# Order of the early loads and place of the x transposes in a hybrid decoder layer

### What is the reference?

```python
D_MODEL = 2048; BATCH = 4; SEQ = 2048; DEC_BATCH = 128; DEC_SEQ = 8
N_HEADS = 8; DK = 128; DV = 256; D_FF = 5632

def layer(x, pos, pool_buf, ret_state, conv_buf, ...):
    h = rmsnorm(x, g_pre_mix)
    proj = jnp.einsum('bld,dn->bln', h, w_in)
    u_pool, q, k, v, g_ret, g_a, g_r = jnp.split(proj, ...)
    a = pool_mix(jnp.concatenate([pool_buf, u_pool], axis=1), pos, w_pool, pool_scale)
    q = rotary(q.reshape(B, L, N_HEADS, DK), pos)
    k = rotary(k.reshape(B, L, N_HEADS, DK), pos) * (DK ** -0.5)
    # o_n = sum_{m<=n} gamma^(n-m) (q_n.k_m) v_m, and the state R that is left behind
    o, R = retention(q, k, v, ret_state)
    ...                                   # group norm of o, silu gate -> r
    m = jax.nn.sigmoid(g_a) * a + jax.nn.sigmoid(g_r) * r
    x1 = x + rmsnorm(jnp.einsum('bld,de->ble', m, w_out), g_post_mix)
    ...                                   # h2 = rmsnorm(x1); up, causal conv, gelu gate, down
    return x1 + rmsnorm(f, g_post_ffn), new_pool, R, new_conv
```

### What does the change do?

The seven loads of `htok` and the two halves of k keep their order. The first 32 columns of the constants (the gains) are loaded alone; the rest of them and the first rotary tables wait for the first `htok` tile. The rotary tables lie by partition, so that a partition's rows are read in one piece (3,584 bytes for `cs0`, 5,120 for `cst`; 512 bytes a tile before). The three first f32 tiles are issued before `cst`, once the third of the four k weight loads has landed. The u weights are issued behind the first q and k weights. No x tile is turned during k's second half: all ten are turned in the M stage, and ScalarE norms two of them, instead of four, before it.

```diff
-TA_AFTER_K = {4: 0, 6: 1}
-TA_AFTER_M = {1: 2, 3: 3, 5: 4, 7: 5, 9: 6, 11: 7, 13: 8, 14: 9}
+TA_AFTER_M = {1: 0, 3: 1, 5: 2, 6: 3, 8: 4, 9: 5, 11: 6, 12: 7, 14: 8, 15: 9}
...
-    cs_in = din("cs", [17, 128, 128])
+    cs_in = din("cs", [128, 17 * 128])
...
             for t in range(7):                      # TensorE
                 k_proj(1, t)
-                if t in TA_AFTER_K:
-                    transpose_x(7 + TA_AFTER_K[t])
...
-            w.wait_ge(d_tab, "all")                 # ScalarE
             square(0)
             square(1)
+            w.wait_ge(d_tab, "all")
...
             for t in range(7):
-                if t in (0, 2, 4):
-                    norm_a(7 + t // 2)
+                if t in (3, 5):
+                    norm_a(7 + t // 4)
                 weigh(1, t)
-                if t in (1, 3, 5):
-                    norm_b(7 + t // 2)
-            norm_a(10)
-            norm_b(10)
+                if t in (4, 6):
+                    norm_b(6 + t // 3)
...
-            w.wait_ge(d_tab, "all")                 # VectorE
+            w.wait_ge(d_gt, "all")
             evict_x(0)
             evict_x(1)
+            w.wait_ge(d_tab, "all")
...
             for t in range(7):
                 rotary0(1, t)
-                if t in (1, 3, 5):
-                    root(7 + t // 2)
-                if t in TA_AFTER_K:
-                    evict_x(7 + TA_AFTER_K[t])
-            root(10)
+                if t in (4, 6):
+                    root(6 + t // 3)
...
-            load_u(0)                               # GpSimd
             load_qk(0, 0)
             load_qk(0, 1)
+            load_u(0)
...
-            e.dma_start(out=tab, in_=tab_in)        # SyncE
-            e.dma_start(out=cs0, in_=cs_in[0:7].rearrange("t p c -> p t c"))
-            w.wait_ge(d_ht[4], "all")
-            e.dma_start(out=cst[:, 0, :], in_=cs_in[16])
-            e.dma_start(out=cst[:, 1:10, :], in_=cs_in[7:16].rearrange("t p c -> p t c"))
-            for idx in range(7, 17):
+            e.dma_start(out=tab[:, 0:32], in_=tab_in[:, 0:32])
+            w.wait_ge(d_ht[0], "all")
+            e.dma_start(out=tab[:, 32:520], in_=tab_in[:, 32:520])
+            e.dma_start(out=cs0, in_=cs_in[:, 0:896].rearrange("p (t c) -> p t c", t=7))
+            w.wait_ge(d_wk[1][0], "all")
+            load_x(7)
+            load_x(8)
+            load_x(9)
+            e.dma_start(out=cst, in_=cs_in[:, 896:2176].rearrange("p (t c) -> p t c", t=10))
+            for idx in range(10, 17):
                 load_x(idx)
...
+                if hp == 0:                         # SyncE, ahead of the retention states
+                    w.wait_ge(p_tr, 16)
                 for s in range(5):
                     load_state(hp, s)
```

More of the change, by code:

```diff
@@ L283, in build_program @@
             "a_gl", "a_dn"))
-        d_tab, d_ident, d_cs0, d_cs, d_band, d_wpool, d_u, d_nr, d_np, d_sc0, d_sc, d_nc, d_misc, d_gb, d_yc = map(S, (
-            "d_tab", "d_ident", "d_cs0", "d_cs", "d_band", "d_wpool", "d_u", "d_nr", "d_np", "d_sc0", "d_sc", "d_nc", "d_misc",
+        d_gt, d_tab, d_ident, d_cs0, d_cs, d_band, d_wpool, d_u, d_nr, d_np, d_sc0, d_sc, d_nc, d_misc, d_gb, d_yc = map(S, (
+            "d_gt", "d_tab", "d_ident", "d_cs0", "d_cs", "d_band", "d_wpool", "d_u", "d_nr", "d_np", "d_sc0", "d_sc", "d_nc", "d_misc",
             "d_gb", "d_yc"))
@@ L309, in build_program @@
                   v_rot, v_st, v_gn, v_uo, v_m, v_b, v_h2, v_cv, v_dn, a_nrm, a_kp, a_M, a_v, a_u, a_kpp, a_T, a_st, a_gn,
-                  a_z, a_cast, a_sg, a_b, a_cv, a_gl, a_dn, d_tab, d_ident, d_cs0, d_cs, d_band, d_wpool, d_u, d_nr,
+                  a_z, a_cast, a_sg, a_b, a_cv, a_gl, a_dn, d_gt, d_tab, d_ident, d_cs0, d_cs, d_band, d_wpool, d_u, d_nr,
                   d_np, d_sc0, d_sc, d_nc, d_misc, d_gb, d_yc] + d_x + d_ht + d_wk[0] + d_wk[1] + d_qk + d_v + d_g + d_mask + d_st + d_sto
@@ L1414, in load_x @@
                 e.dma_start(out=xf[idx % 3], in_=xsrc(LOOP[idx - 7])).then_inc(d_x[idx % 3].h, d_x[idx % 3].up(idx, 16))
-            e.dma_start(out=tab, in_=tab_in).then_inc(d_tab.h, d_tab.up("all", 16))
-            e.dma_start(out=cs0, in_=cs_in[0:7].rearrange("t p c -> p t c")).then_inc(d_cs0.h, d_cs0.up("all", 16))
-            w.wait_ge(d_ht[4], "all")
-            e.dma_start(out=cst[:, 0, :], in_=cs_in[16]).then_inc(d_cs.h, d_cs.up(None, 16))
-            e.dma_start(out=cst[:, 1:10, :], in_=cs_in[7:16].rearrange("t p c -> p t c")).then_inc(
+            e.dma_start(out=tab[:, 0:32], in_=tab_in[:, 0:32]).then_inc(d_gt.h, d_gt.up("all", 16))
+            w.wait_ge(d_ht[0], "all")
+            e.dma_start(out=tab[:, 32:520], in_=tab_in[:, 32:520]).then_inc(d_tab.h, d_tab.up("all", 16))
+            e.dma_start(out=cs0, in_=cs_in[:, 0:896].rearrange("p (t c) -> p t c", t=7)).then_inc(
+                d_cs0.h, d_cs0.up("all", 16))
+            w.wait_ge(d_wk[1][0], "all")
+            load_x(7)
+            load_x(8)
+            load_x(9)
+            e.dma_start(out=cst, in_=cs_in[:, 896:2176].rearrange("p (t c) -> p t c", t=10)).then_inc(
                 d_cs.h, d_cs.up("all", 16))
-            for idx in range(7, 17):
+            for idx in range(10, 17):
                 load_x(idx)
@@ L1677 @@
         pos_all = np.maximum(pos_all, 0)
-        cs = np.stack([_cs_table(pos_all[t * 128:(t + 1) * 128]) for t in range(16)]
-                      + [_cs_table(16384 + (np.arange(128) % 8))], axis=0)
+        cs = [_cs_table(pos_all[t * 128:(t + 1) * 128]) for t in range(16)]
+        cs = np.concatenate(cs[:7] + [_cs_table(16384 + (np.arange(128) % 8))] + cs[7:], axis=1)
         if half not in band_cache:
@@ L1692 @@
             "wk": wk, "wqk": wqk, "wv": wv, "wu": wu, "wg": wg, "wp": wp, "wo": wo, "wup": wup, "wdn": wdn,
-            "gvec": gvec, "tab": tab, "ident": ident, "masks": masks, "cs": cs, "bands": bands, "bandh": bandh,
+            "gvec": gvec, "tab": tab, "ident": ident, "masks": masks, "cs": np.ascontiguousarray(cs), "bands": bands, "bandh": bandh,
         })
```

### What does the profiler show before the change?

How to read it: one execution, slowest core, us unless ns; L and a number is a source line. 1 busy time by engine, 2 the same in 40 slices (tenths; PEclk the granted TensorE clock), 3 DMA queues, 4 the chain that set the end, 5 groups by cost and what they waited for, 6 DMA issues and landing times.

```text
span 2185.1 us, 33746 instructions; the slowest of 8 cores (2177.4 to 2185.1 us)
## 1 busy us (share of the span) xinstructions
PE 2113.9 (97%) x12672; PEld 1187.7 (54%) x12672; DVE 921.6 (42%) x1689; ACT 816.5 (37%) x1679; POOL 106.1 (5%) x204
## 2 busy tenths in 40 slices
PE   5699999999999999999999999999999999999998
PEld 3356565556555665554445666666666665444443
DVE  4554533553255335432655554545454543000023
ACT  2563431452144215511435555555555553000010
POOL 1000010001000100010000000000000001001000
PEclk9899999999999999999999999999999999999999
DMA  9757482639253835485866343435343436937289
GB/s 156 178 138 154 91 141 36 140 83 151 40 133 76 139 61 130 74 136 117 214 190 135 58 78 59 78 59 78 59 78 58 76 60 124 168 73 135 54 226 299
DMA packets 101532, 247.56 MB, mean 113 GB/s; under 512 B 26342, under 2 KB 64354, under 8 KB 87402
## 3 DMA queue, kind: packets, MB, share of 16 engines
q0 software_dynamic: 28800, 133.95, 39.5%
q1 hardware_dynamic: 69980, 102.01, 16.5%
q10 hardware_dynamic: 2592, 9.44, 1.2%
HBM read 328.68 MB, written 46.35 MB: 172 GB/s over the span
## 4 chain that ended last, share of the span: by engine, by line
PE 83%; DMA 8%; ACT 4%; DVE 3%; issue 2%; DVEq 0%; POOL 0%; SPq 0%; ACTq 0%; POOLq 0%
PE ps L700 31%; PE ps L626 17%; PE ps L716 13%; PE ps L494 6%; PE ps L679 4%; PE ps L503 3%; PE ps L485 3%; DMA arena<-xall 2%; DMA arena<-xs 2%; PE ps L468 1%; DMA arena<-x1d 1%; DMA y_main<-arena 1%; ACT arena L799 1%; DVE arena L1051 1%; DMA arena<-arena 1%
## 5 line engine op out<-in xcount | busy, mean ns | idle before, releaser
L700 PE MATMUL ps<-arena 128*128 128x384 bf16 (+1 forms) x4224 | 687.9, 326 | 1.4 <-DMA arena<-arena 1.4
L700 PEld LDWEIGHTS ps<-arena 128*128 128x128 bf16 x4224 | 413.2, 98 | 276.0 <-issue 1.7
L626 PE MATMUL ps<-arena 128*128 128x384 bf16 (+1 forms) x2304 | 380.2, 326 | 0.1
L716 PE MATMUL ps<-arena 128*128 128x512 bf16 x1584 | 342.2, 379 | 0.4 <-DVE arena L1268 0.4
L626 PEld LDWEIGHTS ps<-arena 128*128 128x128 bf16 x2304 | 224.4, 98 | 147.4 <-issue 0.4
L716 PEld LDWEIGHTS ps<-arena 128*128 128x128 bf16 x1584 | 154.9, 98 | 187.4 <-issue 0.8
L1223 DVE SCALAR_TENSOR_TENSOR arena<-arena 128x1184 f32<-128x1184 f32 x88 | 127.7, 1452 | 266.3 <-ACT arena L936 257.5
L863 ACT ACTIVATE arena<-ps 128x386 f32<-128x386 f32 x144 | 70.0, 492 | 273.2 <-PE ps L626 235.1
L494 PE MATMUL ps<-arena 128*128 128x512 bf16 x640 | 149.2, 379 | 0.0
L485 PE MATMUL ps<-arena 128*128 128x512 bf16 x640 | 144.7, 379 | 0.0
L951 ACT ACTIVATE arena<-ps 128x512 bf16<-128x512 f32 x36 | 21.5, 597 | 299.5 <-PE ps L716 289.8
(11 more groups left out here) (151 smaller groups left out, 1966.5 us busy)
## 6 DMA issues: line engine op xcount, KB each, us to landing
arena<-wup POOLq DMA_DIRECT2D x44, 1024.0 KB, 10.2
arena<-wg POOLq DMA_DIRECT2D x48, 512.0 KB, 12.8
arena<-wdn POOLq DMA_DIRECT2D x44, 512.0 KB, 9.7
arena<-xall SPq DMA_DIRECT2D x17, 1024.0 KB, 7.8
arena<-sr SPq DMA_DIRECT2D x64, 256.0 KB, 4.4
nr_s<-arena SPq DMA_DIRECT2D x64, 256.0 KB, 3.3
x1d<-arena SPq DMA_DIRECT2D x9, 1024.0 KB, 3.9
arena<-x1d SPq DMA_DIRECT2D x9, 1024.0 KB, 13.9
```

The costliest lines, as they stand in the source:

```text
L626: ins = e.matmul(ps[:, bank * 512:bank * 512 + c1 - c0], lhsT=G[i % 6][:, kc, :], rhs=hT[:, kc, 126 + c0:126 + c1], start=(kc == 0), stop= ...
L700: ins = e.matmul(ps[:, bank * 512:bank * 512 + c1 - c0], lhsT=wb[:, kc, hf * 128:(hf + 1) * 128], rhs=h2T[:, kc, c0:c1], start=(kc == 0), ...
L716: ins = e.matmul(PSf(bank), lhsT=actT[:, kc, 128 * t:128 * t + 128], rhs=DS[down_slot(pc)][:, kc % 4, :], start=(kc == 0), stop=(kc == NJ ...
```

### How fast was the old version?

| | before |
|---|---|
| time, median of 3 runs | 2186.55 us (2186.53 to 2187.07) |
| profiled execution's own time | 2186.63 us |
| its span on the slowest core | 2185.1 us (cores 2177.4 to 2185.1 us) |
| granted TensorE clock, mean of a core | 0.992 to 0.995 |
| TensorE busy | 2113.9 us, 97% |
| VectorE, ScalarE busy | 921.6 us (42%), 816.5 us (37%) |
| chain that ended last | PE 83%, DMA 8%, ACT 4%, DVE 3%, issue 2% |

### What happened to the run time?

The kernel now needs 0.79% less time.

The kernel takes 2168.81 us (median of 4 runs, 2168.57 to 2171.16) against 2186.54 us of the kernel before beside it: a ratio of 0.9921, 95% interval 0.9906 to 0.9935. That is 17.7 us less, where 16.5 us were forecast. Each time in this document is a median that leaves out executions in which the cores of one die, or of both, showed a lower granted clock and took several per cent longer. The profiled execution took 2171.16 us and its slowest core is again core 5, with a span of 2169.6 us.

A forecast was written before the change was run, and what follows sets the result against it. TensorE was taken to set the pace near the start. The M stage ending 17.7 us earlier, plus 1 us, less 2 us, was stated as net 16.5 us, giving 2170.0 us, range 2166.0 to 2177.0 us.

The forecast's parts named there:

- 20.88 + 7.0 us: k's second half: six tiles took 20.88 us, the two left cost 7.0 us at that rate; k ends near 83.7 us.
- 60.0 us with ten transposes: M stage: 57.9 us with eight transposes, two more at 1.06 us each; it would end near 143.7 us, 17.7 us earlier.
- The term with the wrong sign: TensorE's 10.6 us wait for k's first weights: 1 us given back, as first tables no longer precede the first x tile.
- The term that was too large: Estimated 2 us loss: x loads compete with k's last weight half, and ten norms share ScalarE with the M evictions.
- 17.7 + 1 - 2: Start of the kernel: M stage ending 17.7 us earlier, 1 us of weight wait back, 2 us lost; net stated as 16.5 us.
- The way to slower that did not happen: Ahead of the fourth weighting: late xs stalls ScalarE's norm, k's products back up, the wait returns; about 2192 us; slower 0.03.

### Why was the prediction right?

**The main cause.** Before the change TensorE stood still for 15.7 us in the second half of k's projection (the products of seven earlier tiles with the k weights), because its next instruction turned the core's own first x tile, xs, which landed only 45.9 us after its issue. xs stood behind a rotary table that was read in pieces of 512 bytes and took 43.2 us. With the whole change that wait is gone and the time falls from 2186.54 to 2168.81 us. Storing the table by partition, with nothing else changed, took 13.3 us off the kernel before: the table then landed in 13.2 us, xs in 22.5 us, and the wait was gone. So the pieces in which the table was read made xs late enough to hold TensorE up.

**Two cures for one wait.** All changes of the loads alone, with the two transposes left inside k, took the time from 2185.42 us to 2173.52 us; the engines' new order alone, with xs as late as before, took it to 2173.74 us. Each takes off about 12 us, and both together 17.7 us, less than their sum. They meet in the same 15.7 us, and on the slowest core each leaves some 6 us elsewhere: the loads alone leave 6.1 us of waits for evictions in the M stage (the 16 steps that multiply the earlier tiles with the weighted k), since ScalarE norms four x tiles ahead of it and then stands for the next ones; the order alone leaves 6.1 us behind k, since ScalarE stands at its norm of xs. The whole change leaves 1.2 and 0.9 us there. So once xs is early, the place of the transposes still counts, because it sets when the later x tiles are wanted.

**The terms of the sum, on core 5** (the slowest in both profiled executions)**.** k's second half was forecast to run through in 20.88 + 7.0 us (six tiles as measured, two more at their rate) and took 27.79 us. The M stage was forecast at 60.0 us with ten transposes and took 59.85 us. Those two carry the result, and both were read from rows of the same instructions. The 20.88 us had been measured at the higher granted clock; behind the wait the clock was lower, as windows of core 5 show, four of the kernel before and one of the one after (from:to, length, busy time of PE, PEld, DVE, ACT and POOL, then granted clock, DMA share, GB/s):

```profile
92.40:94.00 1.60, 1.54 (x15) 1.57 (x16) 0.51 (x1) 1.59 (x1) 0.00 (x0) 0.50 0.48 87
94.00:96.00 2.00, 2.00 (x9) 0.88 (x7) 1.19 (x4) 1.91 (x8) 0.00 (x0) 0.50 0.90 319
96.00:98.00 2.00, 2.00 (x8) 0.75 (x6) 1.83 (x3) 2.00 (x5) 0.00 (x0) 0.65 0.55 139
98.00:100.00 2.00, 2.00 (x11) 0.87 (x9) 1.86 (x2) 1.91 (x2) 0.00 (x0) 1.00 0.13 20
```

```profile
80.00:90.00 10.00, 8.78 (x41) 3.90 (x40) 5.10 (x12) 8.80 (x19) 1.06 (x2) 1.00 1.00 199
```

So the wait cost more than its own length. TensorE had stood still for 15.7 us; behind that its granted clock was 0.50, the lower of its two levels (1.2 of 2.4 GHz), rose between 96 and 98 us and was 1.00 from 98 us on. In that stretch the 16 matmuls of the transpose took 1.87 us in place of 1.06 us, and the next 32 matmuls of k 8.69 us in place of 7.0 us, 2.5 us together. The forecast took this in, because it went by absolute starts of the stages. Shorter waits did the same: behind 3.7 us in the M stage (the loads alone) the granted clock was 0.50, and 28 matmuls took 8.99 us in place of 6.20 us; behind 3.9 us in k's second half (the tables by partition alone) it was 0.50 too, and 72 matmuls took 18.20 us where 15.7 us were due.

**The term with the wrong sign.** I had credited 1 us of the 10.6 us of waits for k's first weights, because the first tables no longer stand ahead of the first tile. Instead these waits grew to 13.4 us, k's second weight half came 1.8 us later on core 5 (31.12 against 29.32 us), and k's second half started 1.9 us later (57.77 against 55.84 us). The first tile did come earlier (11.12 against 12.37 us), but the end of this stretch is set by the weights. The DMA from 0 to 10 us, before and after the change:

```profile
DMA packets 1324, 1.27 MB, mean 127 GB/s; under 512 B 179, under 2 KB 1075, under 8 KB 1321
```

```profile
DMA packets 448, 0.71 MB, mean 71 GB/s; under 512 B 303, under 2 KB 303, under 8 KB 431
```

Before, 0.73 MB of tables went through while GpSimd's casting loads were only starting; with the change they come 10 us later, beside the weights that TensorE waits for. With the tables issued at once, and all else as in the change, k's second half started at 54.4 us (median of the eight cores) against 56.2 us on the same chip with the tables behind the first tile, and the kernel took 2166.0 us, 19.4 us less than the kernel before on that chip. So this part of the change costs TensorE some 2 us at the start, and holding the first tables back was no gain; in the whole time the intervals of the two kernels overlap (ratios of 0.9893 to 0.9928 and 0.9906 to 0.9935).

**The term that was too large.** The 2 us set against competition for k's last weights and against norms that crowd ScalarE did not come up: the weights' last half was in time (no wait within k's half), and the waits in the M stage are 1.2 and 0.9 us, 2.1 us together, where the M stage before had three of its own of 1.8 us together. This error and the last one nearly cancel, so that the net came out so near is in part luck. With the measured terms, 17.7 us less 1.9 us of late start, plus 0.26 us (the M stage began 27.62 us behind the start of k's half, against 27.88 us) and 0.15 us (59.85 against 60.0 us), the sum is 16.2 us, which is what the next stage starts earlier on core 5. The forecast's own terms, 17.7 + 1 - 2, make 16.7 us and not the 16.5 us that it states.

**What stays open.** The medians of the eight cores at the start of the next stage differ by 16.9 us, the measured times by 17.7 us, the two profiled executions by 15.5 us. The rest, about a microsecond either way, no run here takes apart. Nor has every part of the change a run of its own. No run puts xs ahead of a table in the old small pieces. And the u weights, issued at 7.92 us before and landed 58.7 us later, shared the engines of the DMA with the table and xs; after the change they are issued at 62.96 us, as xs lands. From 57 to 63 us of the kernel after, SyncE's queue had the engines almost to itself (queue, packets, MB, share of the 16 engines' time; q0 is the casting queue):

```profile
q1 hardware_dynamic: 250, 1.88, 92.9%
q0 software_dynamic: 18, 0.07, 5.6%
```

So the 9.4 us in which xs landed, against 22.5 us with the tables by partition alone, owe something to a casting queue that had run empty; how much of it is due to the u weights is not shown.

**The way to slower that did not happen.** It was that ScalarE would stand for a late xs and the wait come back whole, at 2192 us. With the engines' new order and xs as late as before its condition was met: ScalarE stood 9.7 us at its norm of xs. The kernel was still 11.7 us faster, since TensorE finished k meanwhile, and 6.1 us came back. The price was set too high because I let TensorE stop with ScalarE.

### What carries over to other kernels?

When TensorE waits for an engine, follow the chain back to the load, and look at what stands ahead of that load in its own queue: here a table of 576 KB in small pieces cost more than the 1 MB tile behind it, and its layout alone was worth 13 us. Look at whether the queues are full before you put loads strictly in the order of need: here, while the casting loads were only starting, there was room for the tables, and what went out in that time delayed nothing that set the end. Count a wait of several microseconds on TensorE at more than its length, if the matmuls behind it run at the lower clock. Where two edits cure the same wait, expect their gains to overlap, and look in each one alone for the wait that is left.

### What did the runs show of the hardware?

Small pieces were slow beside a full queue, and not at the start, when the casting loads were only starting. In the kernel before, the first tables, 448 KB in pieces of 512 bytes issued at the start, landed after 4.4 to 8.0 us on the eight cores; by partition, in pieces of 3,584 bytes at the same place, they took 3.8 to 6.8 us. The later table, 576 KB in pieces of 512 bytes, took 43.2 us, while the casting queue was full; 640 KB in pieces of 5,120 bytes in the same place took 13.2 us. From 45 to 60 us of the kernel before (q0 is the casting queue, q1 SyncE's; packets, MB, share of 16 engines' time):

```profile
q0 software_dynamic: 310, 2.28, 93.3%
q1 hardware_dynamic: 311, 0.15, 5.6%
```

and from 41 to 57 us of the same kernel with the tables by partition, when the table and x tiles went through SyncE's queue:

```profile
q0 software_dynamic: 266, 1.90, 70.2%
q1 hardware_dynamic: 263, 1.61, 31.7%
```

With both queues full, each moved as many packets as the other, so the bytes of SyncE's queue went with the size of its pieces: 0.15 MB in 15 us, 1.61 MB in 16 us. The Trainium skill (DMA: Bandwidth & Descriptors, section "Queues, rings and completion order") says that each DMA engine takes turns between the queues it has work for, a packet at a time. The trace agrees: 310 packets to 311, and 266 to 263. The Trainium skill (DMA: Bandwidth & Descriptors, section "Specifications") gives 512 bytes as the least transfer for full rate. The first tables do not speak against it (pieces of 512 bytes were about as fast as larger ones); beside a full queue pieces of 512 bytes moved 576 KB in 43.2 us, 14 GB/s, and there the measurement decides.
